# Down-projection weights loaded as one 8 KB run per partition, with the activations transposed from every second column

### What is the reference?

```python
def expert_block(args):                       # 512 tokens, D_MODEL = D_EXPERT = 1024
    xblk, e = args
    hgu = jnp.dot(xblk, w_gate_up[e]) + b_gate_up[e]
    gate = jnp.minimum(hgu[:, :D_EXPERT], SWIGLU_LIMIT)
    up = jnp.clip(hgu[:, D_EXPERT:], -SWIGLU_LIMIT, SWIGLU_LIMIT)
    act = (up + 1.0) * (gate * jax.nn.sigmoid(SWIGLU_ALPHA * gate))
    return jnp.dot(act, w_down[e]) + b_down[e]
```

### Which lines change?

Tile q of the down weights holds rows 256q to 256q + 255 before and after. Before, partition p holds rows 256q + p and 256q + 128 + p, which are two runs of 4 KB in DRAM. After, it holds rows 256q + 2p and 256q + 2p + 1, one run of 8 KB. Half j of the tile then has the rows of parity j, so the transposes of the activations take, for k = 2q + j, the 128 columns 256q + j, 256q + j + 2, and so on. The transposes of the gathered rows of x keep their columns.

```diff
-        dn_d = w_down[0].rearrange("e (q j p) n -> e q p j n", p=P, j=2)
+        dn_d = w_down[0].rearrange("e (q p j) n -> e q p j n", p=P, j=2)
...
-            def transpose_rows(src, done, first_bank=6):
+            def row_columns(k):
+                return slice(k * P, (k + 1) * P)
+
+            def act_columns(k):
+                return slice(k // 2 * 2 * P + k % 2, (k // 2 + 1) * 2 * P, 2)
+
+            def transpose_rows(src, done, columns=row_columns):
                 for q in range(2):
                     for j in range(4):
                         k = 4 * q + j
-                        last = tr(bank[first_bank + q][:, j * P:(j + 1) * P], src[:, k * P:(k + 1) * P], ident)
+                        last = tr(bank[6 + q][:, j * P:(j + 1) * P], src[:, columns(k)], ident)
                 last.then_inc(done, 1)
 
-            def transpose_few(src, done, b=6):
+            def transpose_few(src, done, b=6, columns=row_columns):
                 for k in range(KD):
-                    last = tr(bank[b][:, k * FEW:(k + 1) * FEW], src[0:FEW, k * P:(k + 1) * P], ident[0:FEW, 0:FEW])
+                    last = tr(bank[b][:, k * FEW:(k + 1) * FEW], src[0:FEW, columns(k)], ident[0:FEW, 0:FEW])
                 last.then_inc(done, 1)
...
             def acts(i, rows):
                 pe.wait_ge(act_ready, i + 1)
                 pe.wait_ge(xl_ready, rows)
-                transpose_rows(g_t, at_mm)
+                transpose_rows(g_t, at_mm, columns=act_columns)
 
             def acts_few(i, rows):
                 pe.wait_ge(act_ready, i + 1)
                 pe.wait_ge(xl_ready, rows)
                 held()
-                transpose_few(g_t, at_mm)
+                transpose_few(g_t, at_mm, columns=act_columns)
```

### Where does the old version spend its time?

One profiled execution on the slowest core, in us unless ns is written; L12 is line 12 of the kernel. 1 busy time (PEld: TensorE's weight loads), 2 busy tenths in 40 slices (PEclk: granted clock), 3 DMA queues, 4 the chain that ended last, 5 costly groups with the idle time before them and its releaser, 6 DMA issues.

```text
span 1668.8 us, 20520 instructions
## 1 busy us (share of the span) xinstructions
PE 1518.4 (91%) x6772; PEld 1120.8 (67%) x6772; DVE 1300.9 (78%) x1052; ACT 1056.1 (63%) x879; POOL 594.3 (36%) x161
## 2 busy tenths in 40 slices
PE   5998986989977699999998999999989999899987
PEld 3775656984333477777776776777767777677763
DVE  5257725533283699999998999999989999899954
ACT  3235354241110678987987888788878887798843
POOL 0000202000000016667652466265733576146613
PEclk8999997999987799999999999999999999999999
DMA  7311013101226789999999999999999999999943
GB/s 249 110 51 51 1 43 116 44 1 63 92 87 234 289 342 416 396 409 404 404 391 388 400 409 381 381 407 385 399 390 384 408 391 380 392 394 400 401 167 128
DMA packets 98331, 466.41 MB, mean 279 GB/s; under 512 B 13122, under 2 KB 13634, under 8 KB 65092
## 3 DMA queue, kind: packets, MB, share of 16 engines
q1 hardware_dynamic: 91124, 449.10, 67.9%
q0 software_dynamic: 7168, 16.79, 4.1%
HBM read 452.87 MB, written 21.63 MB: 284 GB/s over the span
## 4 chain that ended last, share of the span: by engine, by line
PE 56%; DVE 16%; DMA 15%; issue 7%; ACT 4%; SPq 2%; DVEq 0%; ACTq 0%
DMA W<-in_w_down_dram 14%; PE PS L888 11%; DVE WR L1853 9%; PE PS L893 5%; PE PS L940 5%; PE PS L518 4%; PE PS L964 4%; PE PS L771 3%; PE PS L516 3%; PE PS L796 2%; PE PS L948 2%; PE PS L649 1%; ACT QKR L1308 1%; PE PS L660 1%; PE PS L917 1%
## 5 line engine op out<-in xcount | busy, mean ns | idle before, releaser
L1853 DVE TENSOR_TENSOR WR<-W,w_hi 128x2048 fp32r<-128x2048 f32 x383 | 854.7, 2285 | 30.5 <-ACT w_hi L1342 30.1
L1342 ACT ACTIVATE w_hi<-W 128x2048 fp32r<-128x2048 f32 x383 | 721.7, 1915 | 129.4 <-PE PS L888 55.0
L2043 POOL COPY g_idx<-slots 128x1 int32 (+1 forms) x16 | 133.1, 8317 | 162.5 <-DMA total_rows<-QK,d_few 79.4
L903 PE MATMUL PS<-w_hi,xh 128*128 128x512 f32 x512 | 143.3, 402 | 15.2 <-ACT w_hi L1342 15.2
L908 PE MATMUL PS<-WR,xh 128*128 128x512 f32 x512 | 147.6, 410 | 8.7 <-DVE WR L1853 4.0
L2043 POOL COPY g_few<-slots 64x1 int32 (+1 forms) x16 | 60.2, 3764 | 266.2 <-DMA total_rows<-ET,d_idx 102.0
L2058 POOL DMA_INDIRECT total_rows<-ET,d_idx x16 | 121.2, 7576 | 88.5 <-ACT ET L1325 87.2
L888 PE MATMUL PS<-w_hi,xh 128*128 128x512 f32 x512 | 139.8, 395 | 0.0
L888 PE MATMUL PS<-w_hi,xl 128*128 128x512 f32 x512 | 137.8, 391 | 0.0
L893 PE MATMUL PS<-WR,xh 128*128 128x512 f32 x512 | 137.3, 390 | 0.0
L908 PEld LDWEIGHTS PS<-WR,xh 128*128 128x128 f32 x512 | 90.8, 189 | 56.2 <-DVE WR L1853 40.3
(11 more groups left out here) (366 smaller groups left out, 2413.6 us busy)
## 6 DMA issues: line engine op xcount, KB each, us to landing
W<-in_w_gate_up_dram SPq DMA_DIRECT2D x256, 1024.0 KB, 19.6
W<-in_w_down_dram SPq DMA_DIRECT2D x128, 1024.0 KB, 20.9
W<-in_w_in_dram SPq DMA_DIRECT2D x6, 2048.0 KB, 9.4
W<-in_w_out_dram SPq DMA_DIRECT2D x1, 4096.0 KB, 12.9
W<-in_w_ple_gate_dram SPq DMA_DIRECT2D x2, 2048.0 KB
XA<-in_xT_dram SPq DMA_DIRECT2D x4, 512.0 KB, 7.1
W<-in_w_in_dram SPq DMA_DIRECT2D x4, 512.0 KB, 7.8
QK<-in_x_dram SPq DMA_DIRECT2D x1, 2048.0 KB, 7.8
```

The source lines that it names most:

```text
L903: last = mm(bank[n], xh[:, k, :], w_hi[k % HI_SLOTS][:, n * 512:(n + 1) * 512], start=False, stop=False)
L1342: A(w_hi[k % HI_SLOTS][:, :], raws[k], ACT.Copy).then_inc(hi_ready, 1)
L1853: V.tensor_tensor(lows[k], raws[k], w_hi[k % HI_SLOTS][:, :].bitcast(F32), ALU.subtract).then_inc(lo_ready, 1)
L2043: G.tensor_copy(idx, tokens).then_inc(gi_ready, 1)
```

### How fast was the old version?

| | before |
|---|---|
| median of 3 runs | 1669.62 us |
| profiled execution, its own time | 1670.64 us |
| its span in the profile | 1668.8 us |
| TensorE busy | 1518.4 us (91%) |
| VectorE busy | 1300.9 us (78%) |
| ScalarE busy | 1056.1 us (63%) |
| HBM read | 452.87 MB |
| DMA packets | 98331 |
| down loads, from issue to landing | 128 of 1024 KB, median 20.9 us |
| gate-up loads, from issue to landing | 256 of 1024 KB, median 19.6 us |

### What happened to the run time?

Change in run time: -0.36%.

The kernel went from 1668.55 us to 1663.53 us, medians of 7 runs each on one chip. The ratio is 0.9964, with a 95% interval of [0.9953, 0.9976]: about 0.36% or 6 us faster. The profiled execution took 1663.53 us, with a span of 1661.7 us.

What follows compares the result with a forecast made beforehand. Transfers were taken to bound the expert stage, engines 3 to 5% behind. 16,384 fewer packets at 10 ns save 10 us over 16 engines, about 6 us of it left, with nothing added for transposes: 1664 us, range 1653 to 1674.

Steps and rivals of the forecast that it cites:

- the transfers bound the expert stage: Expert stage, about 600 to 1600 us: DMA share 1.00 between 900 and 1300 us, and ScalarE waits for weights.
- 3 to 5% behind: Expert stage: the engines were put only 3 to 5% behind the transfers that bound it.
- Four resources: Expert stage: four resources nearly full at once; DMA, TensorE and VectorE get numbers, the fourth is not named there.
- The price of a packet: Weight queue: a packet costs 0 to 21 ns beside its bytes; 10 ns taken, saving 10 us of transfer time.
- a line through two stretches of the queue: Start (1.92 KB packets, 90.5 ns) and mixed stretch (5.56 KB, 222 ns) give 36 ns per KB, 21 ns per packet.
- the stretch of 8 KB packets: Gate-up's 8 KB runs almost alone moved 392 GB/s, the mixed stretch 401, so the fixed part may be zero.
- How much of it reaches the end: Expert stage: of 10 us saved in transfers, the engines close behind leave about 6 us.
- the strided transposes add nothing: TensorE, eight transposes per expert: matmuls outlast the weight loads, a full expert's eight span about 1 us; nothing added.
- The way to a slower end: Gathers, scatters and transposes slowed by half a microsecond per expert: 16 us, so 1685 us; slower overall had 0.15.

### Why was the prediction right, and where its terms were off?

**The cause.** The kernel became about 6 us faster (ratio 0.9964 [0.9953, 0.9976], 1663.53 us) because the down weights reach SBUF in 16,384 fewer packets while the 16 DMA engines are full. With the new row order kept but its two rows sent as two packets of 4 KB, the kernel took 1671.38 us, ratio 1.0001: nothing was left. With the new load alone and the transposes as before (its products pair wrong rows, so it is a measurement and not a usable kernel) it took 1662.18 us, ratio 0.9948. So the number of packets pays, and neither the order in DRAM nor the transposes.

**That the transfers bound the expert stage** was said from a DMA share of 1.00 and ScalarE's waits for weights. It held in so far as fewer packets helped, and making gate-up's packets 4 KB too cost time (1678.77 us, ratio 1.0052) with the work of the engines unchanged in size and number. The engines were said to be 3 to 5% behind; TensorE's 193.09 and 188.14 us of 200 leave 3.5 and 6%, VectorE's 190 us leave 5%. Four resources were called nearly full; if ScalarE is the fourth, its 164 of 200 us are well short of that.

**The price of a packet** was the weak term. It was given as 0 to 21 ns from a line through two stretches of the queue, with 10 ns taken in the middle. The runs give it directly. In three kernels with 91,124 packets in the queue, the packets took 1133, 1135 and 1137 us of 16 engines, and in two with 74,740 they took 1123 and 1123 us. The difference of 12 us, times 16, over 16,384 is about 12 ns per packet. The single packets say the same: between 700 and 1500 us before the change a 4 KB packet took 159 ns in the median (166 in the mean) and an 8 KB packet 309 (321), so two of the first cost 9 to 10 ns more than one of the second. The 10 ns came out close, in part by luck: the line through two mixtures gave 21 ns and the stretch of 8 KB packets spoke for none, so they could not tell the price from zero. The trace before could have, packet by packet.

A page of the Trainium skill, DMA: Bandwidth & Descriptors, section "Why small descriptors are slow (HBM only)", names a fixed overhead of about 3 cycles in the DMA engine for each packet. These runs agree that there is a fixed part, also between 4 and 8 KB, and put 9 to 12 ns on it here; they do not show where in the engine it sits.

**A second way in which packets can cost** was not foreseen and is not separated by these runs. SyncE is held up when it issues loads: between 700 and 1500 us, 77 to 97 of its issues took over 1 us in the three kernels with 91,124 packets, 23 in the two with 74,740, and 196 with all weights in 4 KB packets. Loads that are issued late could also slow the loop. Against this as the main cause stands that the DMA share between 900 and 1300 us was 1.00 before, so the engines did not lack work, and that 9 to 12 ns for each of 16,384 packets, over 16 engines, is 9 to 12 us and enough for the gain.

**How much of it reaches the end.** Of 10 us, 6 were expected to be left, because TensorE and VectorE stand close behind. The transfers became 10 us shorter between the two traces (12 us over all the runs), and the kernel about 6 us by its ratio (7 us between the two profiled spans). With the new load alone about 8 us arrived. So the size was right. That the rest is lost to the engines close behind is not shown. Between 700 and 1600 us ScalarE did wait 18.5 us less for weights and 17.6 us more for TensorE to free tiles. But with the strided transposes alone, and so without the saved packets, it waited 15.8 us less and 14.8 us more, and the kernel gained nothing that is clear of the noise.

**That the strided transposes add nothing** was right for the time and wrong in its reason. The reason was that the products outlast the weight loads. They still do, and the transposes grew all the same: for the experts with up to 64 rows the weight loads went from 138 to 213 ns and the products beside them from 223 to 282 ns, and the eight transposes together from 0.71 to 1.17 us. The eight of a full expert went from 1.26 to 1.34 us. That is 8.6 us over 32 experts. With the strided transposes alone the kernel took 1668.62 us beside 1670.52, ratio 0.9994 [0.9977, 1.0011], so at most 1.8 us of it reach the end. TensorE was busy for 188 to 194 of each 200 us between 900 and 1300 us, so it had gaps that can take up the rest; that they did is argued and not shown.

**The way to a slower end** was that packets of 8 KB hold back the gathers and scatters and the strided read slows the transposes, together 16 us. The transposes alone grew by 8.6 us, without effect on the time. The scatter of the full experts took 12.1 us to land before and after, that of the few-row ones went from 8.8 to 10.4 us, and the gather into `ZT` from 8.7 to 9.8 us. But the bigger packets are not what did it: with the new load alone the last two took 9.3 and 8.5 us, and with the strided transposes alone, at the old packets, 10.3 and 9.2 us. In the list of waits, GpSimd alone waits for them.

### What carries over to other kernels?

When the DMA engines' share of a stage is 1.00, count the packets and not only the bytes: doubling the run in each partition from 4 to 8 KB moved 1.1% more bytes in the same time here (306.11 against 302.68 MB in q1 between 700 and 1500 us, both at a share of 94.0%). A trace prices a packet directly: compare the times of single packets of two sizes. A permutation of the contraction index is a cheap way to get longer runs, since only the other operand has to follow it. Before a changed wait is called an effect, look for it in the kernel that has only the other half of the change: here ScalarE's waits moved by nearly as much without the saved packets.

### What did the runs show that was not expected?

- A weight load of TensorE that reads every second float32 column takes 209 to 213 ns where adjacent columns take 138 to 140. The transposes of the gathered x rows in the same kernel, which kept adjacent columns, stay at 140 ns. The Trainium skill, SBUF — State Buffer, section "Door 1: The DMA port swizzle (why `[64,N]` ≈ `[32,N]`)", says that a stride is free as long as two reads fall into each line of 16 bytes. Every second float32 column still meets that, so by the page these weight loads would cost nothing more. The trace shows half as much again, and the measurement decides.
- Splitting gate-up's 8 KB packets cost more per packet than joining the down weights' 4 KB packets gave back: 1158 against 1123 us for 32,768 more packets is 35 us x 16 / 32,768, about 17 ns, against 12. The median 4 KB packet took 159 ns in both, so the difference lies in a part of slower packets (mean 169 against 166 ns). Whether the row order of gate-up in DRAM, or the larger number of packets, makes them slower was not tried.
- The issue of a down load by SyncE (median 383 ns before) takes 333 ns with 8 KB packets, and 558 ns where the two rows of a partition are written in swapped halves as two packets. Since the latter kernel runs at ratio 1.0001, a median issue that is 0.2 us longer costs nothing that is seen here. The long issues are another matter: up to 5967 ns before and 1064 ns with 8 KB packets.
